# Reordering five joins of a two-layer transformer kernel: half a weight split, a head's maxima, a rotation's DMA issuer and the last sum of squares

## The edit

Five places are touched.

1. After the expert stage, VectorE makes the low part of one unit (number kc + 4) before the second reciprocal of the norm, not behind two products that need that norm.
2. In rope_results (selected attention), ScalarE copies the maxima of the first pair of heads (max_to_rows) right behind the last staged result, ahead of that chunk's w_hi and of the DMAs of its rotation.
3. In sliding attention, TensorE makes the last four sets of maxima of the first eight heads halfway through the last query unit. VectorE reads the last eight sets together, with the sinks behind them, ahead of rotations and splits. ScalarE negates and copies them right behind the last staged result.
4. The last rotation's four DMAs are issued by SyncE, not by ScalarE. The sink terms and the choice matrix (CHOOSEW) come later in their engines' orders.
5. In the last feed-forward network, the first of the two sums of squares of the final norm goes into the last unit, four chunks in, and VectorE adds the squares one step earlier. The loop of output units of that network is unrolled in TensorE's program.

```diff
@@ SyncE @@
+            e, last = E0["q3b"] + 2 * (QUAD - 1), TURN0["q3b"] + QUAD - 1
+            sp.wait_ge(lin_free, later_result(2 * QUAD - 1) + 1)
+            sp.wait_ge(ev_used, e - 2)
+            for x in range(4):
+                to, of = 32 * x, 32 * (x ^ 1)
+                sp.dma_start(staged(e + 1, T2)[to:to + 32, :], staged(e, T2)[of:of + 32, :]).then_inc(halves_moved[last % 2], 16)
@@ TensorE, feed-forward output @@
+                            if m == 11 and cut:
+                                unit(*at, hidden_of(part), chunks=range(cut), first=False, last=False, late=True, marks=False)
+                                gathered_sum("nfin", T2, [0])
+                                unit(*at, lambda k: hidden_of(part)(cut + k), chunks=range(cut, chunks.stop), first=False, last=True, late=True)
...
+                    out_units(0)
+                    out_units(1, cut=4)
@@ TensorE, sliding attention @@
             for c in range(QUAD, 2 * QUAD):
                 n, r = U["q3b"] + c - QUAD, later_result(c)
+                if c == 2 * QUAD - 1:
+                    half = KC // 2
+                    unit(n, n % SLOTS, r, r % PAIRS, T2, x_of(T2), chunks=range(half), last=False, marks=False)
+                    for f in range(W_FILLS * (c - QUAD), W_FILLS * (c - QUAD + 1)):
+                        window_maxima(f)
+                    unit(n, n % SLOTS, r, r % PAIRS, T2, lambda k: x_of(T2)(half + k), chunks=range(half, KC), first=False)
+                    break
@@ ScalarE, rope_results @@
                     stage((r0 + c) % PAIRS, e, e % EV_SLOTS, T2, back=2, scale=SCALE if c >= scale_from else 1.0)
+                    if c == count - 1:
+                        between(c - 1)
+                        between(c)
                     high_weights(n0 + c + AHEAD)
                     swap_halves(e, TURN0[name] + c, r0 + c + 1)
...
+                if c == 11:
+                    for half in range(2):
+                        max_to_rows(0, half)
             rope_results("rope2", U["ks"], 12, 4, cmp_keys_or_more)
-            for half in range(2):
-                max_to_rows(0, half)
@@ ScalarE, sliding attention @@
+            n, r, e = U["q3b"] + QUAD - 1, later_result(2 * QUAD - 1), E0["q3b"] + 2 * (QUAD - 1)
+            by_unit(n)
+            stage(r % PAIRS, e, e % EV_SLOTS, T2, back=2, scale=SCALE)
+            negative_maxima(0)
+            high_weights(n + AHEAD)
+            window_queries_high(2 * QUAD - 2)
...
-            negative_maxima(0)
-            window_queries_high(2 * QUAD - 1)
-            sink_terms(0)
             for q in range(QUADS):
                 for i in range(N_W):
                     window_exps(q, i)
+                    if q == 0 and i == 0:
+                        window_queries_high(2 * QUAD - 1)
+                    if q == 0 and i == 1:
+                        sink_terms(0)
@@ VectorE, residual @@
-                    if c >= 2:
+                    if norm == "nfin":
+                        if 1 <= c < C - 1:
+                            add_squares(c)
+                    elif c >= 2:
                         add_squares(c - 1)
@@ VectorE, norm before the compressed keys @@
             dve.tensor_tensor(TS[:, 0, 0:T2], TS[:, 0, 0:T2], root1, ALU.mult).then_inc(act_asked, 1)
+            low_weights(U["kc"] + 1 + AHEAD)
 
             dve.wait_ge(act_done, DONE0["nf1"] + 2)
             then(dve.reciprocal(TS[:, 0, 0:T2], TS[:, 0, 0:T2]))
...
-                if c:
+                if c > 1:
                     low_weights(U["kc"] + c + AHEAD)
@@ VectorE, sliding attention @@
-                if c < 2 * QUAD - 1:
+                if c < 2 * QUAD - 2:
...
-                else:
+                elif c == 2 * QUAD - 2:
                     for f in fills:
                         read_window_maxima(f)
+                    by_cosines(c + 1, later_result(c), e)
+                    for f in range(fills.stop, fills.stop + W_FILLS):
+                        read_window_maxima(f)
                     sinks_in_maxima(0)
+                    rotated_sum(c + 1, e, TURN0["q3b"] + c - QUAD)
+                    window_queries_low(c - 1)
+                    low_weights(U["q3b"] + c - QUAD + AHEAD)
+                else:
                     by_cosines(c + 1, later_result(c), e)
                     rotated_sum(c + 1, e, TURN0["q3b"] + c - QUAD)
                     window_queries_low(c - 1)
                     low_weights(U["q3b"] + c - QUAD + AHEAD)
...
+            for f in range(W_FILLS * QUAD, 2 * W_FILLS * QUAD):
                 read_window_maxima(f)
+                if f == W_FILLS * QUAD + 3:
+                    window_queries_low(2 * QUAD - 1)
+                if f == W_FILLS * QUAD + 7:
+                    window_choice()
```

More of the change, by code:

```diff
@@ L1110, in residual, with gathered_sum @@
                     unit(n0 + c, (n0 + c) % SLOTS, r0 + c, (r0 + c) % PAIRS, t, src, None if c else ready)
-            def gathered_sum(stage, t):
-                take_pair(R[stage])
-                for x in range(2):
+            def gathered_sum(stage, t, halves_=range(2)):
+                if 0 in halves_:
+                    take_pair(R[stage])
+                for x in halves_:
                     if x == 0:
@@ L1141, in ffn, with out_units @@
                 n0, r0 = U[f"ffn{layer}_out"], R[f"ffn{layer}_out"]
-                with pe.Fori(0, 2) as i:
+                def out_units(i, cut=None):
                     for j in range(4):
                         for part in range(3):
-                            m = 3 * j + part
+                            m, chunks = 3 * j + part, range(min(KC, FC - part * KC))
                             pe.wait_ge(hid_ready, HID0[f"ffn{layer}"] + min(FC, (part + 1) * KC))
-                            unit(n0 + i * 12 + m, (n0 + m) % SLOTS, r0 + i * 4 + j, (r0 + j) % PAIRS, T2, hidden_of(part),
-                                 chunks=range(min(KC, FC - part * KC)), first=part == 0, last=part == 2, late=True)
+                            at = (n0 + i * 12 + m, (n0 + m) % SLOTS, r0 + i * 4 + j, (r0 + j) % PAIRS, T2)
+                            if m == 11 and cut:
[3 more added lines that the diff above has]
+                            else:
+                                unit(*at, hidden_of(part), chunks=chunks, first=part == 0, last=part == 2, late=True)
+                if layer == 0:
+                    with pe.Fori(0, 2) as i:
+                        out_units(i)
+                else:
+                    out_units(0)
+                    out_units(1, cut=4)
             def early_x(k):
@@ L1729, in _ @@
             ffn(1, "nf_1")
-            gathered_sum("nfin", T2)
+            gathered_sum("nfin", T2, [1])
         @block.scalar
@@ L1870, in swap_halves, with rope_results @@
                     act.dma_start(staged(e + 1, T2)[to:to + 32, :], staged(e, T2)[of:of + 32, :]).then_inc(halves_moved[turn % 2], 16)
-            def rope_results(name, n0, count, scale_from, between=None):
+            def rope_results(name, n0, count, scale_from, between):
                 r0, e0 = R[name], E0[name]
@@ L1878, in rope_results @@
                     stage((r0 + c) % PAIRS, e, e % EV_SLOTS, T2, back=2, scale=SCALE if c >= scale_from else 1.0)
+                    if c == count - 1:
+                        between(c - 1)
+                        between(c)
                     high_weights(n0 + c + AHEAD)
                     swap_halves(e, TURN0[name] + c, r0 + c + 1)
-                    if between and c:
+                    if 0 < c < count - 1:
                         between(c - 1)
-                if between:
-                    between(count - 1)
             act.wait_ge(x_loaded[0], 32)
@@ L2486, in _, with negative_maxima @@
             act.sem_inc(lin_free, 1)
-            for c in range(QUAD, 2 * QUAD):
+            def negative_maxima(q):
+                act.wait_ge(wmax_turned, q + 1)
+                act.activation(NEGW[quad_rows(q), :], PS[0:32, 7, :], ACT.Copy, scale=-1.0).then_inc(wmax_negated, 1)
+                act.wait_ge(wmax_negated, q + 1)
+                for g in range(B_G):
+                    to, of = HD * (1 - g), 32 * q + QUAD * g
+                    act.dma_start(QMW[q][g][to:to + 1, :, :].rearrange("o k n -> o (k n)").bitcast(F32), NEGW[of:of + QUAD, :].bitcast(F32)).then_inc(wmax_rows[q], 16)
+            for c in range(QUAD, 2 * QUAD - 1):
                 rope_unit(U["q3b"] + c - QUAD, later_result(c), E0["q3b"] + 2 * (c - QUAD), TURN0["q3b"] + c - QUAD, SCALE)
@@ L3580, in _, with window_choice @@
                     low_weights(U["q3b"] + c - QUAD + AHEAD)
-            for f in range(W_FILLS * QUAD, W_FILLS * QUAD + 2):
-                read_window_maxima(f)
[L3583 to L3588, removed]
+            def window_choice():
+                dve.wait_ge(rope_ready, ROPE0["q3b"] + QUAD)
+                for g in range(B_G):
```

(10 more changed lines are left out.)

## The program it belongs to

```python
def rms_norm_2(x, g):
    y = xf * lax.rsqrt(jnp.mean(xf * xf, axis=-1, keepdims=True) + EPS)
...
def swa_sink_mixer(h, k, v, w_q, sinks, w_out):      # 16 heads of 64, 2 groups of keys
    q = rope((h @ w_q).reshape(b, s, N_HEADS, HEAD_DIM), jnp.arange(s))
...
    sc = jnp.where(mask, sc, NEG)
    mx = jnp.maximum(sc.max(axis=-1, keepdims=True), sink)
    e = jnp.exp(sc - mx)
    p = e / (e.sum(axis=-1, keepdims=True) + jnp.exp(sink - mx))
    o = jnp.einsum('bgrnqk,bnkgd->bnqgrd', p.astype(vv.dtype), vv)
    return o.reshape(b, s, N_HEADS * HEAD_DIM) @ w_out
...
def second_block(x, ...):
    for layer in range(DEPTH_2):
        hn = rms_norm_2(h, norm_attn[layer])
        h = h + (nsa_mixer if layer == 0 else swa_sink_mixer)(hn, ...)
        h = h + conv_ffn(rms_norm_2(h, norm_ffn[layer]), ...)
    return rms_norm_2(h, final_norm)
```

## The kernel as it stood

| what | us |
|---|---|
| median of three runs | 2058.44 |
| profiled execution, its own time | 2057.86 |
| its span | 2056.1 |
| TensorE (PE) busy in it | 1980.6 (96%) |
| VectorE (DVE) busy | 1416.4 (69%) |
| ScalarE (ACT) busy | 971.7 (47%) |
| PE waits for w_lo of L2608, six in all | 16.7 |
| PE waits for the maxima with sinks (L1627 <- L3537) | 3.7 |
| PE waits for the DMA of the negative maxima (L1642) | 3.3 |
| PE waits for the sum of squares in the last norm (L1124 <- L2669) | 2.1 |
| mean granted TensorE clock of the core | 0.988 |

### Profiler output for the unedited kernel

The page is one execution under the profiler, slowest core; times in us unless marked ns, Lnnn a source line. Parts: engine busy times, 40 slices in busy tenths (PEclk is TensorE's granted clock), DMA queues, the critical chain, the costliest instruction groups (busy, mean ns, idle before and its releaser), DMA issues.

```text
span 2056.1 us, 26641 instructions
## 1 busy us (share of the span) xinstructions
PE 1980.6 (96%) x8972; PEld 1566.9 (76%) x8972; DVE 1416.4 (69%) x2180; ACT 971.7 (47%) x1409; POOL 24.9 (1%) x46
## 2 busy tenths in 40 slices
PE   8999999989999999999999999999998999999997
PEld 7887888877776777766667888888875678888885
DVE  7985443557999765857756888873387568888533
ACT  5666333446777324466664433333364454333321
POOL 0000000001000000000000000000001000000000
PEclk9999999999999999999999999999998999999999
DMA  4210233327999135400002332233341033233332
GB/s 182 82 63 22 92 92 94 100 72 270 357 357 339 49 103 156 120 1 2 1 2 88 89 99 92 92 102 103 104 121 37 3 111 92 94 100 92 102 102 82
DMA packets 65416, 219.06 MB, mean 107 GB/s; under 512 B 9584, under 2 KB 10768, under 8 KB 65200
## 3 DMA queue, kind: packets, MB, share of 16 engines
q1 hardware_dynamic: 60000, 210.77, 31.1%
q10 hardware_dynamic: 5328, 7.15, 1.3%
HBM read 209.04 MB, written 2.10 MB: 103 GB/s over the span
## 4 chain that ended last, share of the span: by engine, by line
PE 80%; DVE 12%; ACT 3%; issue 3%; ACTq 1%; DMA 1%; DVEq 0%; SPq 0%
PE psum L939 56%; PE psum L1349 5%; PE psum L1520 3%; PE psum L1275 2%; PE psum L1322 1%; PE psum L1656 1%; DVE w_lo L2608 1%; PE psum L1503 1%; PE psum L1332 1%; PE psum L1501 1%; PE psum L1103 1%; DVE sig L2852 1%; PE psum L1456 1%; PE psum L1517 1%; ACTq L1870 1%
## 5 line engine op out<-in xcount | busy, mean ns | idle before, releaser
L939 PE MATMUL psum<-x_hi,w_hi 128*128 128x512 f32 (+1 forms) x1344 | 499.1, 382 | 6.8 <-DVE w_lo L2608 5.7
L939 PE MATMUL psum<-x_lo,w_hi 128*128 128x512 f32 (+1 forms) x1344 | 498.7, 382 | 0.0
L939 PE MATMUL psum<-x_hi,w_lo 128*128 128x512 f32 (+1 forms) x1344 | 496.1, 380 | 0.0
L2608 DVE TENSOR_TENSOR w_lo<-raw,w_hi 128x1024 fp32r<-128x1024 f32 x243 | 296.7, 1221 | 189.8 <-ACT w_hi L1755 189.4
L1755 ACT ACTIVATE w_hi<-raw 128x1024 fp32r<-128x1024 f32 x243 | 256.2, 1055 | 199.7 <-DMA raw<-stream 199.0
L939 PEld LDWEIGHTS psum<-x_hi,w_hi 128*128 128x128 f32 x1344 | 247.4, 188 | 62.9 <-DVE w_lo L2608 7.5
L939 PEld LDWEIGHTS psum<-x_lo,w_hi 128*128 128x128 f32 x1344 | 247.1, 188 | 51.8 <-issue 1.4
L939 PEld LDWEIGHTS psum<-x_hi,w_lo 128*128 128x128 f32 x1344 | 247.6, 189 | 50.0
L939 PE MATMUL psum<-hid_hi,w_hi 128*128 128x512 f32 (+1 forms) x688 | 259.2, 384 | 11.7 <-DVE w_lo L2608 11.0
L939 PE MATMUL psum<-hid_lo,w_hi 128*128 128x512 f32 (+1 forms) x688 | 258.5, 384 | 0.0
L939 PE MATMUL psum<-hid_hi,w_lo 128*128 128x512 f32 (+1 forms) x688 | 257.9, 383 | 0.0
(11 more groups left out here) (611 smaller groups left out, 2998.2 us busy)
## 6 DMA issues: line engine op xcount, KB each, us to landing
raw<-stream SPq DMA_DIRECT2D x251, 512.0 KB, 3.5
raw<-experts SPq DMA_DIRECT2D x70, 512.0 KB, 5.2
raw_more<-experts SPq DMA_DIRECT2D x68, 512.0 KB, 5.4
staged<-staged ACTq DMA_DIRECT2D x84, 64.0 KB, 2.9
resid<-x_fm SPq DMA_DIRECT2D x4, 528.0 KB, 6.6
out_fm<-resid SPq DMA_DIRECT2D x4, 512.0 KB, 2.9
consts<-consts_in SPq DMA_DIRECT2D x1, 1373.0 KB, 12.8
kv_pairs<-kv_even_odd ACTq DMA_DIRECT2D x4, 256.0 KB, 4.1
```

The source lines that it names most:

```text
L939: last = pe.matmul(o, wt[:, slot, k * P:(k + 1) * P], m[part], start=start and p == 0, stop=stop and p == 2, skip_group_check=True)
L2608: dve.tensor_tensor(w_lo[:, slot, :], raw[:, slot, :], w_hi[:, slot, :].bitcast(F32), ALU.subtract)\
```

## Expected

The prediction took TensorE, busy for 96% of the span, to bound the kernel. Its terms gave 2058.4 - 6.8 - 2.0 - 0.2 = 2049.4, stated as 2050 us, range 2046 to 2055.

## Timing with the edit

Change in run time: -0.31%.

The changed kernel takes 2052.93 us (median of 7 runs, 2051.67 to 2053.84) against 2058.76 us for the kernel before, measured again beside it (7 runs, 2055.71 to 2062.51). The ratio is 0.9969, with a 95% interval of 0.9959 to 0.9979: faster by 0.31%. The profiled execution has a span of 2052.0 us, against 2056.1 before.

What follows compares the result with a forecast made beforehand.

Steps and rivals of the forecast that it cites:

- 6.8 us from the moved low part: After the experts: low part done before TensorE asks, removing 4.2 us idle and about 2.9 us of lower clock; counted 6.8.
- 2.0 us from sliding attention: Sliding attention: turn, negation and DMA 3.4 us earlier, but TensorE waits anew some 2 us, clock 0.53 stays; counted 2.0.
- 0.2 us from the final sum: At the end: first sum ahead of the last chunks costs 0.86 us there, saves 1.1 behind them; counted 0.2.
- nothing from selected attention: Selected attention: copy of first pair's maxima 0.5 us earlier, its rotation and exponentials later; counted nothing.
- "faster" side of the forecast's 0.3%: Whole kernel: chance 0.68 for faster, against 0.29 for within 0.3% and 0.03 for slower.
- strongest way to a slower kernel: Both attentions: late VectorE reads lower TensorE's clock, later compressed-keys wait absorbs the 6.8 us; 2061 us; slower chance 0.03.

## Afterwards

### Why the prediction was right or wrong

The forecast was 2050 us, with a range of 2046 to 2055 us, as a sum of 6.8 us from the moved low part, 2.0 us from sliding attention, 0.2 us from the final sum and nothing from selected attention. Measured were 2052.93 us, 5.8 us less than before. The direction and the range held. That the gain came out on the "faster" side of the forecast's 0.3% is luck: it is 0.31%, and its interval goes from 0.21% to 0.41%. The kernel came out 3 us above the forecast. The largest term of that in the traces is selected attention, counted as nothing, where the changed kernel's trace loses 3.5 us; the times of all executions do not confirm that size.

**The main cause of the gain is the low part of one weight unit, made before the reciprocal and not behind it.** With this edit alone the kernel took 2051.69 us against 2060.52 (ratio 0.9965, 0.9951 to 0.9980), as much as with all five. TensorE had stood 4.29 us for this low part and then had a mean clock of 0.85 for 19.8 us; with the edit it does not stand, and the clock stays at 1.00. The forecast had 4.2 us of idle time and 2.9 us of lower clock, less 0.3. Measured, the stretch from the first copy of the compressed keys' input to the compression went from 51.4 to 44.1 us, by 7.3, and it is 44.1 or 44.2 us in all eight traces that have the edit. The one trace other than before's that lacks it has 50.0 us, with a shorter stretch of lower clock (3.4 us where before had 6.8). So in the traces the edit is worth 5.9 to 7.3 us, by how long the clock stays down.

**Selected attention: the step that failed.** The forecast said that the copy of the maxima comes 0.5 us earlier, that the rotation and the exponentials come later, and that this is worth nothing. The copy did come 0.5 us earlier, but the stage, from TensorE's turn of the first pair's maxima to its turn of the last's, grew by 3.5 us in the trace (177.5 to 181.0). The forecast did not follow VectorE's order through: its split of weights needs ScalarE's w_hi, the rotation's product needs the DMA, both now stood behind the copies, and the reads of the next pair's maxima stand behind both. TensorE waited 1.36 us for these reads while its clock was down, and the clock stayed down for 13.7 us, not 6.8. With w_hi alone put back ahead of the copies, VectorE waited 3.04 us for the DMA and the stage took 181.3 us; with the DMAs alone issued by SyncE, it waited 2.93 us for w_hi and the stage took 180.9; with both, TensorE did not wait and the stage took 177.0. With the old order of ScalarE it took 177.6. Among ten traces, all six in which either comes late have at least 13.7 us at the lower clock and a stage of 180.9 us or more, and all four in which neither does have 6.8 us and 177.0 to 177.6. This shows the mechanism in the profiled executions. The forecast had named it, the delayed rotation with the lower clock behind it, as its strongest way to a slower kernel, but gave it no price in the sum.

What it is worth over all executions is not shown. The old order there gave a ratio of 0.9958 against 0.9969 and 0.9973 for the whole change, with intervals that overlap; both mends together gave 0.9967, no gain; and the reordering alone gave 1.0007 (0.9997 to 1.0017). Each of these kernels but the whole change has one trace, and several of them had executions with a lower mean clock than the profiled one.

**Sliding attention: a size that came near partly by luck.** The forecast had the turn of the maxima 3.4 us earlier, the DMA's wait unchanged at 3.3 us, a new wait of some 2 us for VectorE's first reads of the second half, the lower clock behind it unchanged, and 2.0 us left. Measured from the first window maxima, the turn came 4.4 us earlier (29.1 to 24.7), the DMA's wait was 3.9 us, and the new wait 3.0 us. By the clock records the lower clock lasted 17.1 us before and 10.2 us in each of the seven traces with this edit. So waits 1.6 us longer than forecast stood against a turn 1.0 us earlier and a shorter stretch at the lower clock, which the forecast did not have. Whether the edit shortens that stretch is open: of the two other traces without it, one also has 17.1 us and one has 10.2 us, with another 3.4 us at the start of the stage. The stage, from the first window maxima to the last window output, was 2.6 us shorter in the first trace. Over the seven traces with this edit it averages 90.1 us, over the three without it 91.4, so 1.4 us is the better figure, with single traces from 90.6 to 92.0 without it and from 89.1 to 90.6 with it. No run has this edit alone.

**The final sum: a saving taken too large.** The forecast was 0.86 us of cost in the last unit and 1.1 us saved behind it. In an execution where the clock was up, ScalarE's root started 3.20 us behind its copy of the last result, against 4.07 before: 0.87 us saved, and so nothing left. The stretch from the last window output to the end of the span is 432.1 or 432.2 us with either order, where the clock is up at the last sum. The changed kernel's first trace has 433.1 us there, but this is not the edit's: the whole change profiled again had 432.2 us, and with the old order put back the kernel was no faster (2053.43 us).

**The rest.** 1.3 us more in the changed kernel's trace lie outside these stretches and are not explained by a run. They are within the scatter: in ten traces that remainder is 1303.4 to 1305.6 us, and 0.4 us of the 1.3 lie ahead of all the edits.

### What to carry to other kernels

When work is moved ahead on one engine, list all that it now stands in front of and follow each into the engines that wait for it: here two results of ScalarE became late at once, and in the traces mending one showed nothing until the other was mended too. Look for a short operation whose input has long been ready but which stands behind a long one on its own engine, as the 1.2 us split did behind a reciprocal of 3.35 us: moving it alone brought as much (2051.69 us) as it did together with four other reorderings (2052.93 us). A short wait that falls in a stretch of lowered clock has to be priced with the clock, not by its own length. And where executions of one kernel scatter by more than the change is worth, one trace for each kernel shows how time is lost in that execution, and not how much on average.

### What the runs showed of the hardware

A wait of 1.36 us came with 6.8 us more at half the clock, and so with 3.5 us of time. Six traces had a wait of this kind there (0.97 to 2.08 us), in all of which TensorE was at 0.50 when it began: the clock stayed down for 13.7 us in five and for 17.1 us in one. In the four traces without it, it stayed down for 6.8 us.

Executions of one kernel can lie 4 to 6 us apart, and the mean granted clock goes with it. With the old order of selected attention put back, three took 2049.5 to 2050.3 us at 0.989 to 0.991, and two took 2053.7 and 2054.3 us at 0.988 and 0.987. Of 46 executions of the kernel before, the 20 at 0.988 or 0.989 took 2056.3 to 2059.4 us and the 18 at 0.984 or 0.985 took 2061.3 to 2063.3 us. The changed kernel had its last two matmuls of the final sum at 1.12 us in one execution and at 2.07 us in another, with the same work ahead of them. "TensorE: Matmul & The Clock Gate" in the Trainium skill (section What's actually happening) says that the number of slow matmuls varies from run to run with the phase of the clock's monitor when the kernel starts. The two executions agree in that the number varies; no run here tells whether it comes from the phase.

Four DMAs of 64 KB, issued in a row, held the queue of the engine that issued them for 2.44 to 2.54 us, on ScalarE as on SyncE; one such DMA took 2.9 to 3.2 us from issue to landing (medians of the ten traces). "DMA: Bandwidth & Descriptors" in the Trainium skill (section Issuing engines are not separate DMA queues) says that starting DMAs from several engines saves only the time of issuing them, usually small beside the DMA itself. For four DMAs at once the issue was nearly as long as one landing here. Yet what the move to SyncE changed was the place in the order: SyncE's began 0.62 us behind the start of ScalarE's copy of the last result, ScalarE's own began 0.63 us behind it in the old order, and 3.02 us behind it where they stood behind the copies of the maxima.
